# Modulation products moved out of the seams of a two-layer decoder step, to places between feed-forward units

**Profiler page.** How to read it: one execution, slowest core, us unless ns; L and a number is a source line. 1 busy time by engine, 2 the same in 40 slices (tenths; PEclk the granted TensorE clock), 3 DMA queues, 4 the chain that set the end, 5 groups by cost and what they waited for, 6 DMA issues and landing times. The chain is left out here.

```text
span 1957.7 us, 33460 instructions
## 1 busy us (share of the span) xinstructions
PE 1716.4 (88%) x13640; PEld 1491.8 (76%) x13640; DVE 765.8 (39%) x1027; ACT 622.1 (32%) x920; POOL 118.8 (6%) x242
## 2 busy tenths in 40 slices
PE   5999998965558999999999999969977577999999
PEld 3999998952345799998999998844445244699999
DVE  2444444233234344445444344110138355254433
ACT  3333333332211233333333334310136233133332
POOL 0000000012300000000000000012200122000000
PEclk9999999977756999999999999969978788899999
DMA  9597446346910664434744347344432365263430
GB/s 386 213 286 296 177 152 280 130 159 219 348 62 25 250 266 172 151 151 173 304 182 160 138 180 291 132 138 129 129 122 123 106 207 175 98 247 129 172 130 28
DMA packets 72414, 353.09 MB, mean 180 GB/s; under 512 B 11567, under 2 KB 36927, under 8 KB 56416
## 3 DMA queue, kind: packets, MB, share of 16 engines
q1 hardware_dynamic: 60880, 316.91, 43.4%
q0 software_dynamic: 11264, 33.76, 5.5%
q10 hardware_dynamic: 144, 0.59, 0.1%
HBM read 344.60 MB, written 18.03 MB: 185 GB/s over the span
## 5 line engine op out<-in xcount | busy, mean ns | idle before, releaser
L448 DVE TENSOR_TENSOR sb_Wlow<-sb_ring,sb_Whigh 128x2048 fp32r<-128x2048 f32 x158 | 362.1, 2293 | 420.5 <-ACT sb_Whigh L445 420.5
L445 ACT ACTIVATE sb_Whigh<-sb_ring 128x2048 fp32r<-128x2048 f32 x158 | 301.6, 1910 | 321.5 <-PE PS L536 183.4
L536 PE MATMUL PS<-sb_Hhigh,sb_Whigh 128*128 128x320 f32 x1344 | 226.1, 310 | 1.5 <-DVE sb_Wlow L448 1.5
L536 PE MATMUL PS<-sb_Hlow,sb_Whigh 128*128 128x320 f32 x1344 | 224.4, 309 | 0.0
L536 PE MATMUL PS<-sb_Hhigh,sb_Wlow 128*128 128x320 f32 x1344 | 224.4, 309 | 0.0
L536 PEld LDWEIGHTS PS<-sb_Hhigh,sb_Whigh 128*128 128x128 f32 x1344 | 203.6, 188 | 4.3 <-issue 2.6
L536 PEld LDWEIGHTS PS<-sb_Hhigh,sb_Wlow 128*128 128x128 f32 x1344 | 204.2, 188 | 0.0
L536 PEld LDWEIGHTS PS<-sb_Hlow,sb_Whigh 128*128 128x128 f32 x1344 | 204.2, 188 | 0.0
L640 ACT ACTIVATE sb_H<-PS 128x320 f32<-128x320 f32 x88 | 38.5, 438 | 413.6 <-PE PS L536 396.0
L683 DVE TENSOR_TENSOR sb_H<-sb_H,PS 128x320 f32<-128x320 f32 x88 | 43.0, 488 | 255.3 <-ACT sb_H L640 255.3
L536 PE MATMUL PS<-sb_Ghigh,sb_Whigh 128*128 128x320 f32 x704 | 119.1, 309 | 0.0
(11 more groups left out here) (416 smaller groups left out, 1896.8 us busy)
## 6 DMA issues: line engine op xcount, KB each, us to landing
sb_ring<-w_slots SPq DMA_DIRECT2D x119, 2048.0 KB, 8.5
sb_s_K<-sb_kT SPq DMA_DIRECT2D x32, 256.0 KB, 6.0
sb_s_K<-sb_kT POOLq DMA_DIRECT2D x32, 256.0 KB, 5.7
sb_s_V<-sb_v SPq DMA_DIRECT2D x32, 256.0 KB
sb_s_V<-sb_v POOLq DMA_DIRECT2D x32, 256.0 KB, 5.4
sb_KS<-slc_kT SPq DMA_DIRECT2D x64, 128.0 KB, 2.7
sb_C<-cmp_k POOLq DMA_DIRECT2D x32, 128.0 KB, 2.7
sb_C<-cmp_k SPq DMA_DIRECT2D x32, 128.0 KB, 2.6
```

The lines of the kernel that those rows point to most:

```text
L445: nc.scalar.activation(Ws[0][:, b], columns, ACT.Copy).then_inc(high_done.sem, 1)
L448: nc.vector.tensor_tensor(Ws[1][:, b], columns, Ws[0][:, b], ALU.subtract).then_inc(low_done.sem, 1)
L536: mm = nc.tensor.matmul(to, Ws[w][:, b, q % KT, i, :], ins[x][:, q, :], start=(first and (w, x) == PASSES[0] and q == tiles[0]), stop=(las ...
```

**Old kernel.**

| what | value |
|---|---|
| time, median of 3 runs | 1962.19 us (1948.56 to 1971.14) |
| the profiled execution's own time | 1959.25 us |
| its span in the profile | 1957.7 us |
| TensorE matmuls busy | 1716.4 us, 88% of the span |
| VectorE busy | 765.8 us, 39% |
| ScalarE busy | 622.1 us, 32% |
| weight slots fetched on the queue of SyncE | 119 of 2048 KB, median 8.5 us from issue to landing |
| modulation products (L311) | 2304 matmul records, 75.6 us busy; 16.1 us idle before them, 15.6 us of it until a weight slot landed |

**Task.**

```python
for li in range(DEPTH):
    mod = (jax.nn.silu(c) @ ada_w[li] + ada_b[li]).reshape(B, 9, 1, D_MODEL)
    h = modulate(x, norm_g[li, 0], mod[:, 0], mod[:, 1])          # rms(x, g) * (1 + scale) + shift
    x = x + 0.5 * mod[:, 2] * swiglu(h, ffn_w_in[li, 0], ffn_w_out[li, 0])
    h = modulate(x, norm_g[li, 1], mod[:, 3], mod[:, 4])
    out, st = even_mixer(h, ...) if li % 2 == 0 else odd_mixer(h, ...)
    x = x + mod[:, 5] * out
    h = modulate(x, norm_g[li, 2], mod[:, 6], mod[:, 7])
    x = x + 0.5 * mod[:, 8] * swiglu(h, ffn_w_in[li, 1], ffn_w_out[li, 1])
```

**Patch.** The lists of the stages are edited, and nothing else. The numbers are the modulation slots, which stay in ascending order. The seams of project0, ffn10 and project1 hold two products instead of three, and the seam of ffn01 holds one instead of three. One more product stands between units in ffn00 (nine instead of eight), two more in ffn01 (five instead of three) and two more in ffn10 (four instead of two). Each tail holds one product as before. As the ring follows the same lists, the order of the fetches changes with them.

```diff
-        STAGES = {"ffn00": ffn_slots(0, 0, ada(0, 1, 2, 3), [], ada(*range(4, 12)), ada(12)),
-                  "project0": project_slots(0, EVEN_SLOTS, ada(13, 14, 15)),
+        STAGES = {"ffn00": ffn_slots(0, 0, ada(0, 1, 2, 3), [], ada(*range(4, 13)), ada(13)),
+                  "project0": project_slots(0, EVEN_SLOTS, ada(14, 15)),
                   "out0": out_slots(0, [], ada(16)),
-                  "ffn01": ffn_slots(0, 1, [], ada(17, 18, 19), ada(20, 21, 22), ada(23)),
-                  "ffn10": ffn_slots(1, 0, [], ada(24, 25, 26), ada(27, 28), ada(29)),
-                  "project1": project_slots(1, ODD_SLOTS, ada(30, 31, 32)),
+                  "ffn01": ffn_slots(0, 1, [], ada(17), ada(18, 19, 20, 21, 22), ada(23)),
+                  "ffn10": ffn_slots(1, 0, [], ada(24, 25), ada(26, 27, 28, 29), ada(30)),
+                  "project1": project_slots(1, ODD_SLOTS, ada(31, 32)),
                   "out1": out_slots(1, ada(33), ada(34)),
                   "ffn11": ffn_slots(1, 1, [], ada(35), [], [])}
-        SEAM = {"ffn00": [0, 1, 2, 3], "project0": [13, 14, 15], "ffn01": [17, 18, 19], "ffn10": [24, 25, 26],
-                "project1": [30, 31, 32], "ffn11": [35]}
-        TAIL = {"ffn00": 12, "out0": 16, "ffn01": 23, "ffn10": 29, "out1": 34}
+        SEAM = {"ffn00": [0, 1, 2, 3], "project0": [14, 15], "ffn01": [17], "ffn10": [24, 25],
+                "project1": [31, 32], "ffn11": [35]}
+        TAIL = {"ffn00": 13, "out0": 16, "ffn01": 23, "ffn10": 30, "out1": 34}
```

**Effect.** The edit saved 1.1% of the run time.

The changed kernel takes 1931.8 us (median of 4 runs, 1923.61 to 1935.49) against 1958.86 us before (4 runs, 1948.56 to 1971.14). The ratio is 0.989 with a 95% interval of 0.9852 to 0.9927: 0.7 to 1.5% faster, or 14 to 29 us of 1959. The two medians themselves lie 27 us apart, near the upper end of that. The profiled execution took 1929.68 us, its span 1928.1.

A forecast was written before the change was run, and what follows sets the result against it. TensorE was taken to be held at four seams by its last modulation product, itself waiting for its slot. From 1962 us, a gain of about 30 and a price of 11 gave 1943 us, range 1930 to 1957.

The forecast's parts named there:

- The forecast sum: Whole kernel: 1962 us less a gain of about 30 us plus a price of 11 us gives 1943 us.
- the starting value: Time of the kernel before the change, taken as 1962 us, from which gain and price were counted.
- the earlier start of the first unit: Without the third product's slot wait, the first unit starts 5.7 us earlier in ffn10, 6.7 in project1, 7.2 in project0.
- the dense slot that lands earlier: Next dense slot takes the departed product's place, removing project0's 1.93 us wait and shorter ones in ffn10, project1: some 6 us.
- five moved products: Products now standing where TensorE is never idle cost 2.0 us each, 10 us together.
- the rival: Moved slots delay dense slots in the ring: five cost 29 us, possibly 1976 us; slower by over 1% had chance 0.04.
- The second piece of weights: Its conversion follows the activations on ScalarE and VectorE, taking about 1 us of the gain in each of three seams.
- Its first unit: In ffn01 it starts some 7.7 us late before the change; a short activation wait, about 1.7 us, stays.
- The clock cost: In ffn01, a slower start after the short wait for activations may cost 1 us.

**Why the prediction was right, and which of its steps was not.**

**Time and direction.** It gave 1943 us with 1930 to 1957; measured were 1931.8, near the lower end, and 0.7 to 1.5% less than before. The forecast sum was 19 us less; the edited stretches of the traces show 21.0 to 21.1 less, and the ratio 14 to 29. So the sum held better than the time. Of the 11 us between 1943 and 1931.8, 3 come from the starting value (1962.19 from three runs, 1958.86 from four) and 2 from the sum. The other 6 us or so lie outside the edited stretches; the range covered them by its width.

**Main cause.** In the kernel before, each of the four edited seams ended with a modulation product that waited for its weight slot, and behind it the second dense slot of a projection could be fetched only when the first had been converted. With fewer products in the seam's list both come earlier. The two projections carry most of it: with only their seams cut the kernel took 1935.64 us against 1954.59 (0.9921), and project0 took 96.5 us where it had taken 104.4 to 106.4, project1 79.6 where it had taken 87.2 to 88.9. With only the feed-forward seams cut it took 1950.98 us (0.998, 0.9957 to 1.0004), so the times alone do not show that half's share; the traces have its two stages 6.1 to 7.6 us shorter.

**How it was divided: the step that failed.** The prediction counted 7.2 and 6.7 us for the earlier start of the first unit in the two projections, and beside it some 6 us, in three stages together, for the dense slot that lands earlier, as two gains side by side. Where both come at once the terms do add up: in project0 of the changed kernel the first unit starts 7.0 us earlier and the third 8.2, as the wait of 1.93 us is gone and one of 0.7 is new. But the first gain hangs on the second, and so the early slot is worth more, beside the early start, than the waits that were seen before. With the third product run after the first two units, behind the second slot's first conversion, and the slots in the old order, the first unit started as early as in the changed kernel (5.2 us after the norm's sum began, 12.1 before), but project0 still took 102.55 us and project1 85.87. That is 2.5 and 2.4 us less than the means of three traces in which these stages are unedited (105.1 and 88.3). The changed kernel gained 8.6 and 8.7 on the same means. So some 6 us in each projection hang on the dense slot's place in the ring: the early start alone turned into a wait for that slot, whose fetch went out 13.1 us after the norm's sum began (0.2 us before it in the changed kernel) and which was converted 11.6 us later. The sum came out right because the change does both at once; for the earlier start alone its term was wrong (2.5 us in project0, not 7.2). The other half by itself, the second slot fetched early with three products still in the seam, was not tried. Taking the wait for the third product's slot away in another way, by having no product at the end of the stage before, showed the same: the first unit started 6.7 us after the norm's sum began, and project0 took 103.4 us.

The Trainium skill ("Perfetto Trace Analysis", section "Optimization Strategy") advises to find the gaps on the engine that one optimizes and to see which semaphore each waits for. The trace agrees: the gap of 3.77 us in project0 named the slot. The gap that took its place when that one was closed alone, 3.54 us for the converted weights, had been only 1.93 us long in the trace of before.

**The price.** Forecast were 2.0 us for each of five moved products. A moved product lasts 1.96 us in the trace after, 2.1 with its transposes, and ffn00, where one product was added and nothing taken away, grew by 1.82 us (2.6 against the mean of five traces). No matmul of a dense stage waited for a slot because of them, so the rival, that the moved slots delay the dense slots in the ring, did not happen. The second piece of weights, which was to hold back about 1 us in each of three seams, held back 0.7.

**ffn01.** Its first unit was to start 7.7 us earlier and, for the clock, to pay 1 us; it started 7.5 us earlier, and the stage became 3.4 us shorter with two products more. The clock cost did not occur in the changed kernel's trace, but it did with the feed-forward seams cut alone, with 1.5 us.

**What the prediction had no term for.** The spans of the traces of before and after differ by 29.6 us, 8.5 more than the edited stretches. The attention stages, which no run edited, took 209.8 to 220.3 and 405.7 to 412.1 us in eight traces, and 217.2 and 220.3, 412.1 and 409.4 in the two of the unchanged kernel. So differences of this size come without the change. In three later groups of runs the kernel before had medians of 1950.41 to 1954.59 us, so the 1958.86 of the first four runs is on the high side. That none of the 8.5 us belongs to it is not shown, as the two traces of the kernel before lie in the upper half of these ranges; the ratio (14 to 29 us) needs no such part.

**What to carry to other kernels.**

When filler work hides in a wait, its input takes a place in the same queue of fetches as the work behind it: count the places between a slot and the slot that it waits for, not only the filler's own time. A wait that ends a stage's start may hide a second one a few us behind it; follow the chain from the next two units back before adding gains up. A product moved to where the engine is always busy costs its own duration, here 2 us, so the move pays only where it frees more than that.

**What the runs showed of the hardware.**

The granted clock of TensorE after a short wait was not a matter of the wait's length alone. The lines below are stretches of a trace: start and end, length, the busy time of each engine, and then the granted clock as a share of full speed (the last figure but two), the DMA share and GB/s. First the kernel before, in project0 after a wait of 1.93 us for converted weights:

```profile
327.60:331.60 4.00, 4.00 (x17) 4.00 (x18) 2.29 (x1) 1.21 (x2) 0.00 (x0) 0.57 1.02 434
```

Then the first unit of ffn01 with only the feed-forward seams cut, and in the changed kernel, both after a wait of 1.91 us for the activations:

```profile
657.10:661.10 4.00, 3.97 (x17) 4.00 (x18) 4.00 (x11) 3.98 (x10) 0.00 (x0) 0.57 1.01 430
```

```profile
656.10:661.10 5.00, 4.99 (x34) 5.00 (x35) 5.00 (x13) 4.27 (x10) 0.00 (x0) 1.00 1.02 436
```

In the first two the clock lay near the lower level (1.2 of 2.4 GHz, 0.5) for 4 us, in the third at the full one, after the same wait as in the second and behind the same product. The low clock cost 1.5 us there: ffn01 took 253.61 us against 252.08.

Behind waits for a weight slot, both in the kernel before: the second product of the seam of ffn01 after 2.68 us, and the third of the seam of ffn10 after 3.77 us.

```profile
668.70:672.10 3.40, 3.35 (x64) 2.90 (x64) 3.40 (x9) 2.17 (x7) 0.00 (x0) 0.54 0.96 410
926.99:928.90 1.91, 1.91 (x65) 1.71 (x65) 1.91 (x6) 0.00 (x0) 0.00 (x0) 1.00 0.00 0
```

The first ran at 0.54 and took 3.39 us, the second at 1.00 and took 1.96. The Trainium skill ("TensorE: Matmul & The Clock Gate", section "HAM oscillation — how this bites in real kernels") describes a kernel whose waits for DMA put the clock down, so that the products behind them start at half speed. The traces agree that such a wait can do that (0.54 after 2.68 us) and show that a longer one need not (1.00 after 3.77 us).

A gain that leaves a short wait behind should be given a term of that size, here 1.5 us, in the range and not in the middle.
